# Projections of x times the norm weight, with the RMS root applied to the results

**Profiler page.** One profiled execution on the slowest core, in us unless ns is written; L12 is line 12 of the kernel. 1 busy time (PEld: TensorE's weight loads), 2 busy tenths in 40 slices (PEclk: granted clock), 3 DMA queues, 4 the chain that ended last, 5 costly groups with the idle time before them and its releaser, 6 DMA issues.

```text
span 1655.0 us, 21818 instructions
## 1 busy us (share of the span) xinstructions
PE 1542.4 (93%) x7891; PEld 1276.2 (77%) x7891; DVE 1071.2 (65%) x1031; ACT 868.2 (52%) x957; POOL 112.9 (7%) x120
## 2 busy tenths in 40 slices
PE   4998999889999999889887999999999999999996
PEld 3997556679999973568776888888888888888884
DVE  3666422554444424655545888888888888888884
ACT  2454102443333221534344777777777777777773
POOL 2012000210000002100012000000000000000000
PEclk9999999989999999779888999999999999999998
DMA  8342313775553441301048999999999999999981
GB/s 269 114 142 84 127 64 130 207 218 177 152 152 102 165 155 51 111 1 51 1 185 310 409 397 411 409 387 386 362 395 347 408 361 387 374 372 391 353 349 46
DMA packets 218317, 393.59 MB, mean 238 GB/s; under 512 B 11267, under 2 KB 84582, under 8 KB 218230
## 3 DMA queue, kind: packets, MB, share of 16 engines
q1 hardware_dynamic: 208646, 359.48, 59.1%
q0 software_dynamic: 9616, 33.39, 6.9%
HBM read 367.90 MB, written 26.25 MB: 238 GB/s over the span
## 4 chain that ended last, share of the span: by engine, by line
PE 51%; ACT 2%; DVE 2%; issue 2%; DMA 1%; POOL 0%; DVEq 0%; POOLq 0%; ACTq 0%
PE bank L1232 27%; PE bank L1250 13%; PE bank L864 3%; PE bank L1236 3%; PE bank L1163 1%; PE bank L1260 1%; ACT part L1644 1%; PE bank L841 1%; PE bank L1137 1%; PE bank L882 1%; ACT view L1621 1%; DMA total<-view,view 0%; PE bank L1060 0%; PE bank L1183 0%; DVE view L1765 0%
## 5 line engine op out<-in xcount | busy, mean ns | idle before, releaser
L2247 DVE TENSOR_TENSOR part<-view,part 128x2048 fp32r<-128x2048 f32 x264 | 604.7, 2291 | 94.3 <-ACT part L1644 93.3
L1644 ACT ACTIVATE part<-view 128x2048 fp32r<-128x2048 f32 x264 | 506.4, 1918 | 137.7 <-PE bank L1232 84.7
L1232 PE MATMUL bank<-part,xg 128*128 128x512 f32 x1920 | 451.5, 392 | 0.7 <-DVE xg L2252 0.7
L1232 PEld LDWEIGHTS bank<-part,xg 128*128 128x128 f32 x1920 | 359.0, 188 | 75.3 <-issue 1.1
L1250 PE MATMUL bank<-part,hidT 128*128 128x512 f32 x1056 | 248.1, 390 | 6.8 <-DVE hidT L2265 6.6
L1250 PEld LDWEIGHTS bank<-part,hidT 128*128 128x128 f32 x1056 | 197.6, 188 | 49.3 <-DVE part L2247 8.1
L1091 PE MATMUL bank<-hT,ffn_w 128*128 128x320 f32 x1056 | 157.8, 312 | 3.6 <-DVE hT L1760 3.0
L1091 PEld LDWEIGHTS bank<-hT,ffn_w 128*128 128x128 f32 x1056 | 156.1, 189 | 5.6 <-issue 4.1
L864 PE MATMUL bank<-h,e_tile 128*128 128x320 f32 x576 | 91.2, 321 | 12.0 <-DVE e_tile L1751 6.1
L864 PEld LDWEIGHTS bank<-h,e_tile 128*128 128x128 f32 x576 | 88.7, 196 | 14.3 <-DVE e_tile L1751 7.1
L841 PE MATMUL bank<-view,view 128*128 128x128 f32 (+4 forms) x369 | 56.5, 314 | 30.7 <-DMA view<-in_xattn_q_norm 14.8
(11 more groups left out here) (267 smaller groups left out, 1541.0 us busy)
## 6 DMA issues: line engine op xcount, KB each, us to landing
view<-in_moe_w SPq DMA_DIRECT2D x528, 512.0 KB, 7.2
view<-in_ffn_w SPq DMA_DIRECT2D x44, 512.0 KB, 4.7
slots<-view POOLq DMA_DIRECT2D x5, 2560.0 KB, 14.1
view<-in_even_w_in SPq DMA_DIRECT2D x6, 2048.0 KB, 15.9
view<-in_ffn_w SPq DMA_DIRECT2D x8, 1408.0 KB, 6.0
view<-in_attn_w_in SPq DMA_DIRECT2D x3, 2048.0 KB, 7.5
view<-slots POOLq DMA_DIRECT2D x9, 512.0 KB, 6.5
view<-in_xattn_w_k SPq DMA_DIRECT2D x2, 2048.0 KB, 9.9
```

The lines of the kernel that those rows point to most:

```text
L1232: ins = mm(H[g][w], xg[x][:, at], part[u % 3][r][:, (2 * c + w) * 512:(2 * c + w + 1) * 512], start=begin and n == 0, stop=done and n == 2)
L1644: A(part[u % 3][0], RAW[u % DEEP], ACT.Copy).then_inc(sg("split_hi"), 1)
L2247: V.tensor_tensor(part[u % 3][1], RAW[u % DEEP], part[u % 3][0].bitcast(F32), ALU.subtract).then_inc(sg("split_lo"), 1)
```

**Timings so far.**

| what | value |
|---|---|
| time before, median of 3 runs | 1662.13 us (1655.63 to 1663.95) |
| the profiled execution: its own time | 1656.68 us |
| its span in the profile | 1655.0 us |
| TensorE matmul busy | 1542.4 us, 93% of the span |
| VectorE busy | 1071.2 us, 65% |
| ScalarE busy | 868.2 us, 52% |
| GpSimd (POOL) busy | 112.9 us, 7% |
| mean granted TensorE clock | 0.959 of full speed |

**Computes.**

```python
def rms_norm(x, g):
    y = x * lax.rsqrt(jnp.mean(x * x, axis=-1, keepdims=True) + EPS)
    return y * g

for l in range(DEPTH):                       # DEPTH = 2
    h = rms_norm(x, norm_mix[l])             # norm 0 (layer 0), norm 3 (layer 1)
    x = x + (even_mixer(h, ...) if l % 2 == 0 else window_attention(h, ...))
    x = x + cross_attn(rms_norm(x, norm_xattn[l]), ...)          # norms 1 and 4
    h = rms_norm(x, norm_ffn[l])             # norms 2 and 5
    x = x + (swiglu(h, w1, w3, w2) if l % 2 == 0 else moe_swiglu(h, router, ...))

def cross_attn(h, mk, mv, w_q, w_o, q_g):
    q = rms_norm(h @ w_q per head, q_g)
    return softmax(q @ mk.T * X_HDIM ** -0.5) @ mv @ w_o

def swiglu(h, w1, w3, w2):
    return (silu(h @ w1) * (h @ w3)) @ w2
```

**Change tried.** For norms 1, 2 and 4 ScalarE writes the high part of x times the weight straight after the square of each chunk, VectorE writes the low part, and the projection runs on these. For norm 3 ScalarE writes x times the weight, unsplit. GpSimd adds the eight squares into one chunk; one matmul (for norm 3 three, with tokens on partitions) sums that over the channels, and stands behind the first projection of the sub-layer instead of ahead of it. The root is multiplied into what comes out: into q of cross-attention, into the input of silu and the sum of the second matrix of swiglu, and, as the scale of the copy, into `qkv`. Norm 5 keeps its form but takes the sum from GpSimd. Norm 0 stays.

```diff
@@ GpSimd
+        def sum_squares(n):
+            for c in range(1, KC):
+                pool.wait_ge(sg("sq_ready"), KC * n + c + 1)
+                if c > 1:
+                    pool.wait_ge(sg("sq_sum"), 7 * (n - 1) + c - 1)
+                pool.tensor_tensor(sq[:, 0], sq[:, 0], sq[:, c], ALU.add).then_inc(sg("sq_sum"), 1)
@@ TensorE
         def norm(n):
             out = start(("norm", n))
-            for c in range(KC):
-                pe.wait_ge(sg("sq_ready"), KC * n + c + 1)
-                ins = mm(out[:, 0:T], ones_d, sq[:, c], start=c == 0, stop=c == KC - 1)
+            if n == 0:
+                for c in range(KC):
+                    pe.wait_ge(sg("sq_ready"), c + 1)
+                    ins = mm(out[:, 0:T], ones_d, sq[:, c], start=c == 0, stop=c == KC - 1)
+            else:
+                pe.wait_ge(sg("sq_sum"), 7 * n)
+                ins = mm(out[:, 0:T], ones_d, sq[:, 0], start=True, stop=True)
             end(ins, ("norm", n))
...
         def xattn(l):
             for h in range(XH):
-                project_parts(("xq", l, h), XQ[l] + h, 0, h, hT_parts, KC, ready=h_part(1 + 2 * l))
+                project_parts(("xq", l, h), XQ[l] + h, 0, h, norm_parts((1, 4)[l]), KC, ready=h_part(1 + 2 * l))
+                if h == 0:
+                    norm((1, 4)[l])
...
-        norm(1)
         xattn(0)
-        norm(2)
...
                 ins.then_inc(sg(f"ffn_h1_{s}" if w == 0 else f"w13_used{s}"), 1)
+                if first and w == 0:
+                    norm(2)
...
-        norm(3)
         for b, (t0, n) in enumerate(BLOCKS):
             for u in range(3):
...
                 end(ins, ("qkv", b, u))
+                if b + u == 0:
+                    norm_by_token(3)
...
-        norm(4)
         xattn(1)
         norm(5)
@@ ScalarE
                 A(sq[:, c], xT[:, c], ACT.Square).then_inc(sg("sq_ready"), 1)
+                if n in (1, 2, 4):
+                    A(norm_parts(n)[0][:, c], xT[:, c], ACT.Copy, scale=gain(n, c)).then_inc(sg("h_high"), 1)
+                if n == 3:
+                    A(hT[:, c], xT[:, c], ACT.Copy, scale=gain(n, c)).then_inc(sg("h_ready"), 1)
...
         def xattn(l):
-            h_high((1, 4)[l])
-            if l:
-                tile_high(XQ[1] + 1)
+            norm_root((1, 4)[l])
             for h in range(XH):
...
-                out = full(act, ("xq", l, h))
-                A(head(xsq, h), out[:, 0:T], ACT.Square).then_inc(sg("xq_sq"), 1)
+                read(act, ("xq", l, h))
+                A(head(xsq, h), head(qx, h), ACT.Square).then_inc(sg("xq_sq"), 1)
...
         def gate(i, s):
-            act.wait_ge(sg(f"ffn_h1_{s}"), i + 1)
-            act.wait_ge(sg(f"ffn_g{s}"), i + 1)
-            A(sil[s], bank[2 * s][:, 0:T], ACT.Silu).then_inc(sg(f"ffn_sil{s}"), 1)
+            act.wait_ge(sg(f"ffn_pre{s}"), i + 1)
+            A(sil[s], sil[s], ACT.Silu).then_inc(sg(f"ffn_sil{s}"), 1)
...
-                A(qkv[0:n, b, u * 512:(u + 1) * 512], out[0:n], ACT.Copy).then_inc(freed(key), 1)
+                A(qkv[0:n, b, u * 512:(u + 1) * 512], out[0:n], ACT.Copy, scale=rnat[0:n, b:b + 1]).then_inc(freed(key), 1)
...
-        norm(4, tiles={**{c: AO + c + 2 for c in range(6)}, KC: XQ[1]})
+        squares(4, tiles={c: AO + c + 2 for c in range(6)})
+        tile_high(XQ[1])
+        tile_high(XQ[1] + 1)
         xattn(1)
-        norm(5, tiles={0: XO[1] + 2, 2: XO[1] + 3})
+        squares(5, tiles={0: XO[1] + 2, 2: XO[1] + 3})
+        norm_root(5)
@@ VectorE
+        def gained_low(n, c):
+            parts = norm_parts(n)
+            dve.wait_ge(sg("h_high"), KC * SPLIT_BEFORE[n] + c + 1)
+            V.scalar_tensor_tensor(parts[1][:, c], xT[:, c], gain(n, c), parts[0][:, c].bitcast(F32), ALU.mult, ALU.subtract) \
+                .then_inc(sg("h_low"), 1)
...
             residual(("wo", m), m)
-        norm(1)
+            read(dve, ("wo", m))
+            gained_low(1, m)
...
-                dve.wait_ge(sg("xq_sq"), 4 * l + h + 1)
-                V.tensor_copy(head(qx, h), out[:, 0:T]).then_inc(freed(("xq", l, h)), 1)
+                dve.wait_ge(sg("rstd_ready"), RSTD_NO[(1, 4)[l]])
+                V.tensor_tensor(head(qx, h), out[:, 0:T], rstd, ALU.mult).then_inc(freed(("xq", l, h)), 1)
...
+        def scaled(i, s):
+            dve.wait_ge(sg(f"ffn_h1_{s}"), i + 1)
+            V.tensor_tensor(sil[s], bank[2 * s][:, 0:T], rstd, ALU.mult).then_inc(sg(f"ffn_pre{s}"), 1)
...
         with dve.Fori(1, 11) as i:
             w13_low(i, 0)
+            scaled(i - 1, 1)
             g_low(i - 1, 0)
             gated(i - 1, 1)
             w13_low(i, 1)
+            scaled(i, 0)
             g_low(i - 1, 1)
             gated(i, 0)
...
             x = xT[:, 2 * m + t]
-            V.tensor_tensor(x, x, bank[4 + 2 * (m % 2) + t][:, 0:T], ALU.add).then_inc(sg("ffn_out"), 1)
+            link(V.tensor_tensor(sil[t], bank[4 + 2 * (m % 2) + t][:, 0:T], rstd, ALU.mult))
+            V.tensor_tensor(x, x, sil[t], ALU.add).then_inc(sg("ffn_out"), 1)
```

More of the change, by code:

```diff
@@ L150, in build @@
     rstd = take(T)
+    rnat = take(8)
     stat = take(64)
@@ L224, in build @@
     w2_at = top[0]
+    top[0] = x_region + KC * T
+    h4_low = split(take_r("h4_low", KC * T), KC)
     W2S = [view(at, 11 * 256).rearrange("p (k n) -> p k n", k=11) for at in (w2_at, ring_at)]
@@ L297, in build @@
     zeros = prow
+    h4_parts = [hT_parts[0], h4_low]
     slots = nc.dram_tensor("slots", [(PASSES + 1) * P, D], F32, kind="Internal").ap()
@@ L327, in plan_xattn @@
             plan(("xq", l, h), "proj")
+            if h == 0:
+                plan_norm((1, 4)[l])
         for h in range(XH):
@@ L405, in build @@
         plan(("wo", m), "proj")
-    plan_norm(1)
     plan_xattn(0)
@@ L409, in build @@
     uses_before_ffn = list(uses_of)
-    plan_norm(3)
     for b in range(3):
@@ L414, in build @@
             plan(("qkv", b, u), "proj")
+            if b + u == 0:
+                plan_norm(3)
     plan("cskT", "misc")
@@ L436, in build @@
         plan(("ao", m), "proj")
-    plan_norm(4)
     plan_xattn(1)
@@ L528, in build @@
     SPLIT_BEFORE = {0: 0, 1: 1, 2: 2, 4: 3}
-    norm_parts = lambda n: hT_parts if n else h0_parts
+    RSTD_NO = {0: 1, 1: 2, 2: 3, 4: 4, 5: 5}
+    norm_parts = lambda n: [h0_parts, hT_parts, hT_parts, None, h4_parts][n]
     def tile_parts(t):
@@ L718, in _ @@
         pool.dma_start(a["hgrn_state_sample"][0, 0].rearrange("h k v -> k h v"), Ss).then_inc(out_sem, 16)
+        def sum_squares(n):
[4 more added lines that the diff above has]
+                pool.tensor_tensor(sq[:, 0], sq[:, 0], sq[:, c], ALU.add).then_inc(sg("sq_sum"), 1)
         pool.wait_ge(out_sem, 16 * 7)
+        sum_squares(1)
         full(pool, ("wo", KC - 1))
@@ L730, in _ @@
                         .then_inc(sg("rope_tables"), 1)
+        sum_squares(2)
         pool.wait_ge(sg("rope_tables"), 12)
@@ L747, in _ @@
         pool.wait_ge(sg("marks_cleared"), 16)
+        sum_squares(3)
         for b, (t0, n) in enumerate(BLOCKS):
@@ L764, in _ @@
         pool.wait_ge(out_sem, 16 * 11)
+        sum_squares(4)
+        sum_squares(5)
         pool.wait_ge(sg("rows_ready"), 1)
@@ L879, in norm, with norm_by_token @@
             out = start(("norm", n))
-            for c in range(KC):
-                pe.wait_ge(sg("sq_ready"), KC * n + c + 1)
-                ins = mm(out[:, 0:T], ones_d, sq[:, c], start=c == 0, stop=c == KC - 1)
+            if n == 0:
[5 more added lines that the diff above has]
+                ins = mm(out[:, 0:T], ones_d, sq[:, 0], start=True, stop=True)
+            end(ins, ("norm", n))
+        def norm_by_token(n):
+            out = start(("norm", n))
+            pe.wait_ge(sg("sq_sum"), 7 * n)
+            for b, (t0, rows) in enumerate(BLOCKS):
+                ins = mm(out[0:rows, b:b + 1], sq[:, 0, t0:t0 + rows], ones_d[:, 0:1], start=True, stop=True)
             end(ins, ("norm", n))
@@ L1071, in xattn @@
                 project_parts(("xo", l, m), XO[l] + m // 2, m % 2 * P, m, oxT, 4)
-        norm(1)
         xattn(0)
-        norm(2)
         pe.wait_ge(bank_free[0], uses_before_ffn[0])
         for b in range(1, 8):
-            if uses_before_ffn[b]:
+            if uses_before_ffn[b] and b != 3:
                 pe.wait_ge(bank_free[b], uses_before_ffn[b])
@@ L1093, in ffn_tile @@
                 ins.then_inc(sg(f"ffn_h1_{s}" if w == 0 else f"w13_used{s}"), 1)
+                if first and w == 0:
+                    norm(2)
         ffn_tile(0, 0, first=True)
+        pe.wait_ge(bank_free[3], uses_before_ffn[3])
         ffn_tile(0, 1)
@@ L1119, in _ @@
                 for k in range(KC):
-                    pe.wait_ge(sg("h_ready"), 3 * KC + k + 1)
+                    pe.wait_ge(sg("h_ready"), KC + k + 1)
                     ins = mm(out[0:n, :], hT[:, k, t0:t0 + n], w[:, k], start=k == 0, stop=k == KC - 1)
                 end(ins, ("qkv", b, u))
+                if b + u == 0:
```

(79 more changed lines are left out.)

**After the run.** Change in run time: -0.65%.

The changed kernel took 1650.61 us (median of 18 runs, 1640.14 to 1660.18) against 1663.78 us for the kernel before (median of 18 runs, 1652.15 to 1667.97 but for one of 8575.31). The ratio is 0.9935, with a 95% interval of 0.9909 to 0.9961: about 11 us faster, where 28 us were forecast.

The account below looks back on a forecast made before the run. The prediction took each norm to be bound by one chain from last residual to next projection, with TensorE the limit between norms. Terms 6 + 6.5 + 6 + 9 + 2 - 1 were summed to 28 us saved: 1,634 us, range 1,625 to 1,647.

Parts of the forecast that it names:

- the experts only start earlier: Close of the sum: after the norms' savings, the experts' part merely begins sooner; no cost was put down for it.
- The way it named to the other side: Swiglu: GpSimd's additions or VectorE's extra product hold up 22 tiles by 2 us each, giving 1,678 us; slower 0.02.
- The term for norm 2: Norm ahead of swiglu's first matrices: taking the root off the path saves about 6.5 us.
- the last chunk take residual, square, copy and low part: Ahead of the next projection: these take about 2 us while seven earlier chunks keep TensorE busy.
- the eight matmuls and the root are bare time on the path: At each norm: its matmuls, about 4.3 us, and the wait for the first scaled chunk leave the path exposed.
- norm 1: Norm ahead of the first cross-attention's q: saves about 9 us, like norm 4 but with weight tiles split early.
- norm 3: Norm ahead of `qkv`: saves about 6 us.
- norm 4: Norm ahead of the second cross-attention's q: 11 us lost before, some 6 us saved, as a weight-tile wait remains.
- norm 5: Norm ahead of the router: keeps its root; one matmul after a GpSimd addition instead of eight saves about 2 us.
- the wait for its weight tile that was forecast: Norm 4: the first tile's split queues behind the last chunk, ending about 4 us after the last projection.
- VectorE's added products in swiglu: Swiglu: the extra multiplications on VectorE hide under TensorE and cost nothing in the sum.
- The half microsecond put down for q's square: Each cross-attention: q's square now follows VectorE's product, costing about 0.5 us.

**Why the prediction was wrong, point by point.**

The forecast was 28 us; the measured gain is about 11 us (ratio 0.9935, 0.9909 to 0.9961), faster, but the time lies outside the range of 1,625 to 1,647 us. (The terms as written add up to 28.5 us.)

**The main cause of the shortfall is GpSimd's place in the DMA traffic.** The additions of squares for norm 2 were put ahead of the clearing of the expert slots in GpSimd's in-order program. The clearing (five DMAs of 2,560 KB), which the same engine issues, thereby moved from 295 us, under cross-attention, to 354 us, into the first weight loads of swiglu. The DMA engines were then full (share 1.01 instead of 0.60), TensorE waited 11.2 us for weight tiles, and the first matrices of swiglu took 170.9 us instead of 158.4. With the clearing alone moved behind the rotation of the odd layer they took 157.9 us, and the kernel 1637.5 us (ratio 0.9865, 0.9802 to 0.9927), inside the range. With the clearing alone held back to the same place in the kernel before, without any of the new arithmetic, they grew from 158.4 to 163.3 us; TensorE entered swiglu 5.5 us after the clearing's start there, and 1.9 us ahead of it in the changed kernel.

**The step that failed** is "the experts only start earlier", that is, that nothing else would move when TensorE's gaps closed. The sum put what else moves at nothing, without a reason; it measured 12.4 us in the first matrices of swiglu. The prediction priced each new addition on GpSimd against its consumer, and didn't ask what stood behind it in the same program. The way it named to the other side, that GpSimd's additions or VectorE's product ahead of silu hold up swiglu's tiles, had the right place and the wrong mechanism: without that product the first matrices still took 169.9 us, and with the clearing moved they ran without a wait, additions and product in place.

**The term for norm 2 was mis-sized: 6.5 us forecast, 0.3 measured, by a second cause.** The prediction let the last chunk take residual, square, copy and low part, about 2 us, under seven chunks of matmuls. That holds for the last chunk alone. But VectorE added each residual only after the low part of the chunk before, which waited for ScalarE, so that each chunk took 2.2 us against 2.0 us of matmuls, behind a late start; TensorE waited 1.8 us for weight tiles within the last projection, and swiglu began 4.26 us after it had ended. With the low part written one chunk later in VectorE's order, swiglu began 17.3 us after that projection's start instead of 23.5. The time of the whole kernel doesn't separate this from the changed kernel (ratio 0.9884, 0.9812 to 0.9956).

**Up to `qkv` the two causes together make up the shortfall.** With the clearing moved and the low part one chunk later, `qkv` began at 582.1 us instead of 602.0. In the time of the whole kernel only part of this shows, and no more than with the clearing alone moved (1639.5 us, ratio 0.9874, 0.9834 to 0.9913), where TensorE's granted clock in window attention was 0.55, against 0.72 with the clearing alone moved, and the same matmuls took 64.4 us instead of 54.1. At like mean clocks the gain over the kernel before was about 26 us, an estimate from nine executions. Why the clock was lower is open.

**What was right.** That the eight matmuls and the root are bare time on the path: norm 1 gave 9.2 us (9 forecast), norm 3 4.7 us (6), norm 4 4.8 us (6), norm 5 1.5 us (2). Norm 3 fell short by a wait of 1.39 us for the weights of `qkv`, which weren't there yet. Norm 4 kept the wait for its weight tile that was forecast, 3.81 us against about 4; it fell short because the 24 matmuls behind that wait were priced at 3.6 us and took 5.1, at a granted clock of 0.67. VectorE's added products in swiglu did hide under TensorE: with the clearing out of the way, 1,032 matmuls ran without a wait. The half microsecond put down for q's square in each cross-attention came out smaller: ahead of the scores TensorE waited 0.60 us instead of 0.25.

**What was not in the sum.** From `qkv` to the output projection of window attention the changed kernel lost 2.8 us: about 1 us in the projection, which now holds the norm's three matmuls (0.71 us), and about 1.8 us in the transposes behind it. No run took this apart.

**What to carry to other kernels.**

Before work is put into an in-order engine's program, list what stands behind it there, and count the DMAs that engine issues: holding one back can move it from a quiet stretch into a full one. A gap that is removed ahead of a stretch of loads is worth only as much as the loads can follow: at norm 3, 1.39 us of it came back as a wait for the weights of `qkv`. And where two engines hand chunks to and fro, write the consumer's second step for the chunk before, so that neither stands in order behind a round trip.

**What the runs showed of the hardware.**

GpSimd and VectorE slowed each other. In the output projection ahead of norm 2, VectorE's low part took 0.55 us before GpSimd's first addition, and 0.73 to 1.16 us where an addition ran beside it; with the low part written one chunk later, one that fell between two additions took 0.54 us. GpSimd's addition of two 128x320 chunks took 0.86 us alone, and 1.55 to 1.62 us beside VectorE's work on weight tiles in the output projection of window attention. In the Trainium skill, "GPSIMD Engine Reference", section "1. Specifications", GpSimd's SBUF interfaces are shared with VectorE, with contention for VectorE instructions that have two SBUF inputs, as the low part has; these durations agree with it, though no run took the additions away.

TensorE's granted clock went with differences in time as large as the change's: executions of the kernel before at a mean of 0.949 to 0.951 took 1664.9 to 1669.6 us, and those at 0.957 to 0.963 took 1651.7 to 1656.0 us in the same comparison. A wait also showed in the clock behind it: the first 24 matmuls of swiglu took 6.19 us at 0.57 after 4.28 us without a matmul, and 3.79 us at 1.00 after 0.58 us, with the clock in the projection ahead of the wait alike (0.88 and 0.82). The size isn't fixed: in the changed kernel they took 5.05 us at 0.72 after 4.26 us.
